# The order in which down rows are loaded between two expert passes

## Chip, cores and metric

The kernel runs on one core of one Trainium2 chip. The metric is the device time of one execution in microseconds (us); lower is better. Times of before are the median of three runs.

## What is computed

A decoder trunk of two layers over 256 tokens of width 1024, in float32. Each layer has a mixer (SSD and sparse attention), a cross attention and a mixture of experts; the change touches the last only. Each token picks one of 4 groups and in it 2 of 8 experts; an expert is a SwiGLU of width 256.

```python
for g in range(MOE_GROUPS):                       # 4 groups of 8 experts
    hid = (jax.nn.silu(jnp.einsum('nd,edf->nef', t, w_gate_e[g]))
           * jnp.einsum('nd,edf->nef', t, w_up_e[g]))
    hid = hid * combine[:, g, :, None].astype(hid.dtype)
    out = out + jnp.einsum('nef,efd->nd', hid, w_down_e[g]).astype(F32)
```

Each group has 8 MB of gate, 8 MB of up and 8 MB of down weights, so a layer's experts are 96 MB, read from HBM once when four passes do.

## The kernel before

The experts of a group are worked in one **pass** over 32 slots for each expert; the kernel makes one pass for each group and more when an expert has more than 32 tokens. In the run shown there are four passes in each layer. Three stand in the program one by one (`PLAIN = 3`), the rest in a loop. A pass has two **blocks** (`NB = 2`) of 4 experts. For one block SP loads a gate part and an up part (4 MB each) into the ring `wring`, and two parts of down rows (2 MB each), the first and the second half of the expert's width.

The buffers: the ring holds one gate part (two slots) and one up part (two slots). The down rows have four buffers, `drows`: block 0 uses `xs` and `scr`, block 1 uses `qq` and `ga`. The second pass is an exception: the first down part of its block 0 is loaded into `mix_rows` long before (line 744), so that this pass doesn't use `xs`.

All these loads are issued by SP, in program order, each behind the wait that says that its buffer is free. `up` (line 673) waits on `gu_s`, which TensorE counts up when it has used a gate or up part. `down` (line 663) waits for the same buffer's last use: for a first part on `dn_s`, counted when TensorE has used the first rows of a block, for a second part on `ds_s`, counted when a block's down sum is ready. Both begin with a credit of one pass. `experts` (line 682) issues a pass in the order gate, up, down, down for each block; `down_ahead` names parts that were issued earlier. `opening=True` is the first pass, whose loads have an order of their own.

TensorE works a pass in `expert_pass` (line 1221): gather the tokens' columns (matmuls at line 1203), then for each block the gate and up matmuls (line 1263, 64 each, behind a wait for the part's landing), two transposes of the hidden layer (line 1288), the down matmuls (line 1306, behind waits for the down rows), and the scatter back to the tokens (line 1323). Transposes of the slots' weights stand between gate and up of block 0 (line 1281). The gather of the second pass is done inside the first (`early_rows`), that of the third and fourth stands at the pass's beginning, behind the scatter of the pass before and a selection by VectorE (line 2127).

Of the kernel before, what the change touches and what calls it, by code (L numbers as in the profile page):

```python
# [236 lines left out]
NB = E // BE  # L237
# [7 lines left out]
PLAIN = 3  # L245


def last_job(c):

    (st, i) = CHUNKS[c]  # L250
    if st[0] in SEVEN:
        return JOB[(st, PRODUCTS[-1])]
    return JOB[(st, 1 if JOBS_OF[st[0]][0] == 2 else 0)]
# [22 lines left out]
def trunk(nc, x, mem, w_in, w_ssd_o, w_attn_o, w_out, w_cq, w_ckv, w_co, w_group, w_router,  # L276
          w_gate, w_up, w_down, params, consts, gain_final, out):
    with ExitStack() as ctx:
# [3 lines left out]
        def sem(name):  # L282
            return ctx.enter_context(nc.semaphore(name))
# [243 lines left out]
        dn_s = sem("down_first_rows_used")  # L527
# [9 lines left out]
        def filled(eng, l, job):  # L537

            eng.wait_ge(filled_s, l * NJ + job + 1)

        def drained(eng, l, job):

            eng.wait_ge(drained_s[OWNER[job]], l * DRAINS[OWNER[job]] + RANK[job])
# [12 lines left out]
        def settle(eng):  # L556

            eng.nop(nofuse=True)
# [17 lines left out]
        def group_of(engine, i):  # L576

            return number(engine, bass.ds(i, 1), 0, G - 1)
# [15 lines left out]
        def _(sp):  # L594
# [7 lines left out]
            def rows(w, a, b):  # L602

                return w.rearrange("(c p) n -> p c n", p=P)[:, :, a:b]
# [37 lines left out]
            def save_acum(l):  # L642

                drained(sp, l, JOB[(("acumT",), 0)])
                settle(sp)
                sp.dma_start(acum_rows[l].rearrange("t h s -> h t s"), acum_turned).then_inc(ac_saved, 16)
# [13 lines left out]
                row = acum_rows[l, t, g * HG:(g + 1) * HG, :].rearrange("h s -> (h s)")  # L660
                sp.dma_start(mm_[:, (n + 1) % 2, :], bc(row, 0, P)).then_inc(dec_in[n % 2], 16)

            def down(l, u, g, b, i):

                if i == 0:
                    sp.wait_ge(dn_s, u * NB + (b + 1))
                else:
                    sp.wait_ge(ds_s, u * (2 * NB) + (2 * b + 2))
                settle(sp)
                src = w_down[l, g, b * BE:(b + 1) * BE].rearrange("j (k p) n -> p k j n", p=P)  # L670
                sp.dma_start(drows[2 * b + i][:, :, :], src[:, i]).then_inc(d_in_sem[2 * b + i], 16)

            def up(l, u, g, b, i, first=0):

                filled(sp, l, last_job(NCH - W_SLOTS + 2 * i + 1))
                settle(sp)
                sp.wait_ge(gu_s, u * (PARTS * NB) + (PARTS * b + i + 1))
                settle(sp)
                src = (w_gate, w_up)[i][l, g, b * BE:(b + 1) * BE].rearrange("j (p k) n -> p j (k n)", p=P)
                sp.dma_start(up_part[i][:, first:BE, :], src[:, first:BE, :]).then_inc(up_part_in[i], 16)  # L680

            def experts(l, u, g, down_ahead=(), opening=False):

                for b in range(NB):
                    for i in range(PARTS):
                        if opening and b == 0 and i == 1:

                            sp.wait_ge(gu_s, u * (PARTS * NB) + (i + 1))
                            settle(sp)
                            src = w_up[l, g, 0:BE].rearrange("j (p k) n -> p j (k n)", p=P)  # L690
                            for half, got in enumerate((up_half_in, up_part_in[i])):
                                filled(sp, l, last_job(NCH - PARTS + half))
                                settle(sp)
                                js = slice(half * (BE // 2) + 1 - half, (half + 1) * (BE // 2))
                                if half:
                                    sp.dma_start(up_part[i][:, js, :], src[:, js, :]).then_inc(got, 16)
                                    continue
                                after = w_up[l, g, BE].rearrange("(p k) n -> p (k n)", p=P)
                                sp.dma_start(up_part[i][:, 0, :], after).then_inc(up_next_in, 16)
                                sp.dma_start(up_part[i][:, js, :], src[:, js, :]).then_inc(got, 16)  # L700
                            down(l, u, g, 1, 0)
                            filled(sp, l, JOB[(("router", 1), 0)])
                            settle(sp)
                            after = w_gate[l, g, BE].rearrange("(p k) n -> p (k n)", p=P)
                            sp.dma_start(gate_ahead, after).then_inc(gate_ahead_in, 16)
                            continue
                        if opening and b == 1 and i == 0:

                            src = w_gate[l, g, BE:2 * BE].rearrange("j (p k) n -> p j (k n)", p=P)
                            for half, got in enumerate((gate_half_in, up_part_in[i])):  # L710
                                if half == 0:
                                    sp.wait_ge(gate_half_used, l + 1)
                                else:
                                    sp.wait_ge(gu_s, u * (PARTS * NB) + (PARTS * b + i + 1))
                                settle(sp)
                                ks = slice(half * (KC // 2) * F, (half + 1) * (KC // 2) * F)
                                sp.dma_start(up_part[i][:, 1:BE, ks], src[:, 1:BE, ks]).then_inc(got, 16)
                            continue

                        if not (opening and b == 0):  # L720
                            up(l, u, g, b, i, first=int(opening))
                    for i in range(2):
                        if (b, i) not in down_ahead:
                            down(l, u, g, b, i)

            before = 0
            for l in range(DEPTH):
                sp.wait_ge(prm_used, l + 1)
                settle(sp)
                sp.dma_start(prm[:, :], params[l]).then_inc(prm_in, 16)  # L730
                z0 = CHUNK[(("z", 0), 0)]
                ahead_of = {z0 + 2: (0,), z0 + 4: (1, 2), z0 + 5: (3, 4), z0 + 6: (5, 6), z0 + 7: (7,)}
                for c in range(NCH):
                    if c == CHUNK[(("xbc", 4), 0)]:
                        save_acum(l)
                    for n in ahead_of.get(c, ()):
                        acum_to_all(l, n)
                    chunk(l, c, before)
                    if c == CHUNK[(("cq", 0), 0)]:

                        filled(sp, l, JOB[(("memT", 3), 0)])
                        settle(sp)
                        src = w_down[l, 1, 0:BE].rearrange("j (k p) n -> p k j n", p=P)
                        sp.dma_start(mix_rows, src[:, 0]).then_inc(mix_in, 16)

                        drained(sp, l, JOB[(GATES[3], 4)])
                        settle(sp)
                        sp.dma_start(rw[:, :, 0:G], rows(w_group[l], 0, G)).then_inc(router_in, 16)
                        sp.dma_start(rw[:, :, G:G + G * E], rows(w_router[l], 0, G * E)).then_inc(router_in, 16)

                filled(sp, l, last_job(CHUNK[(("cv", 1), 0)]))
                settle(sp)
                sp.dma_start(up_ahead, w_up[l, 0, 0].rearrange("(p k) n -> p (k n)", p=P)).then_inc(up_ahead_in, 16)
                filled(sp, l, last_job(CHUNK[(("cq", 1), 0)]))
                settle(sp)
                down(l, before, 0, 0, 0)
                up(l, before, 0, 0, 0)
                filled(sp, l, JOB[(("xpv", 3), 0)])
                settle(sp)
                drained(sp, l, JOB[(("cq", 1), 4)])  # L760
                settle(sp)
                down(l, before, 0, 0, 1)
                down(l, before, 0, 1, 1)
                experts(l, before, 0, down_ahead=[(0, 0), (0, 1), (1, 0), (1, 1)], opening=True)
                down(l, before + 1, 1, 0, 1)
                for i in range(1, PLAIN):
                    experts(l, before + i, i, down_ahead=[(0, 0), (0, 1)] if i == 1 else [])
                if l == DEPTH - 1:

                    sp.wait_ge(dn_s, (before + 2) * NB + 1)  # L770
                    settle(sp)
                    sp.dma_start(fgain, gain_final).then_inc(fin_in, 16)
                total, after = passes(sp, SP, l)
                with sp.Fori(PLAIN, total) as i:
                    experts(l, before + i, group_of(SP, i))
                before = after
# [1539 lines left out]
```

## Time and profile before

| | us |
|---|---|
| median of three runs | 1497.14 |
| lowest, highest | 1496.86, 1499.22 |
| profiled execution, its time | 1496.66 |
| its span in the trace | 1494.9 |
| TensorE busy (matmuls) | 1376.9 |
| VectorE busy | 842.3 |
| ScalarE busy | 383.5 |

The profile is of one execution. Times in its rows count from the span's start. "Idle" is the time for which an engine stood ahead of an instruction, with the instruction or the transfer that ended it. A matmul row gives the line, the output and the operands' names, the number of instructions, and the idle time in brackets. SPq is SP's queue of DMA issues.

### The profile page before, as it was taken

To read this page: it belongs to the slowest core of one execution; us is meant where nothing else is said; L and a number is where in the kernel's file an instruction comes from. 1 tells how busy PE (TensorE), PEld (TensorE's weight loads), DVE (VectorE), ACT (ScalarE), POOL (GpSimd) and SP (SyncE) were. 2 spreads that over 40 slices of the span, in tenths; PEclk is the share of its full clock that TensorE was granted. 3 is DMA by queue.
4 is the path that set the end of the run, shared out by engine and by line. 5 is a ranking of instruction groups with operands and counts; after the bars stand their busy time and mean duration, and the time that the engine had idled before them with its cause. 6 is when DMAs were issued, how large, how long until landed. Compare 5 with 4: busy or idle time off the path is not lost.

```text
span 1494.9 us, 23994 instructions
## 1 busy us (share of the span) xinstructions
PE 1376.9 (92%) x9670; PEld 1095.7 (73%) x9670; DVE 842.3 (56%) x1605; ACT 383.5 (26%) x867; POOL 70.1 (5%) x65
## 2 busy tenths in 40 slices
PE   8999999999999999767699999999999999978674
PEld 7888888899999654424288888889999996534241
DVE  5477878796875342112265878787958653322022
ACT  2222567421111111001122235576111021111001
POOL 0000420000000000000000014100000000000000
PEclk9999999999999999989999999999999999998998
DMA  9434443353663789999963455433346646999996
GB/s 318 164 119 178 169 156 113 114 197 114 226 229 111 312 352 390 417 415 417 389 223 124 159 183 173 152 114 127 128 149 214 217 187 266 395 389 415 418 417 245
DMA packets 119102, 358.56 MB, mean 240 GB/s; under 512 B 12112, under 2 KB 14544, under 8 KB 103376
## 3 DMA queue, kind: packets, MB, share of 16 engines
q1 hardware_dynamic: 118448, 354.93, 62.6%
q8 instruction: 78, 1.28, 0.4%
q0 software_dynamic: 544, 2.10, 0.4%
q14 instruction: 32, 0.26, 0.1%
HBM read 355.89 MB, written 1.11 MB: 239 GB/s over the span
## 4 chain that ended last, share of the span: by engine, by line
PE 79%; DMA 16%; DVE 2%; issue 1%; SPq 0%; ACT 0%; DVEq 0%; POOL 0%; POOLq 0%; ACTq 0%
PE bank L920 21%; PE bank L923 18%; PE bank L889 13%; DMA ga<-in_w_down_e 11%; DMA wring<-in_w_up_e 5%; PE bank L870 5%; PE bank L1263 5%; PE bank L1203 4%; PE bank L844 3%; PE bank L1040 2%; PE bank L1323 2%; PE bank L1306 1%; PE bank L1129 1%; PE bank L1116 1%; PE bank L1065 1%
## 5 line engine op out<-in xcount | busy, mean ns | idle before, releaser
L889 PE MATMUL bank<-hT,wring 128*128 128x256 f32 x896 | 196.2, 380 | 0.0
L889 PEld LDWEIGHTS bank<-hT,wring 128*128 128x128 f32 x896 | 169.3, 190 | 23.9 <-issue 0.7
L1263 PE MATMUL bank<-wring,big 128*32 128x256 f32 x1472 | 100.7, 421 | 34.7 <-DMA wring<-in_w_up_e 19.9
L2220 DVE TENSOR_TENSOR h<-bank,h 128x512 f32<-128x512 f32 x64 | 44.3, 692 | 116.7 <-PE bank L1323 116.7
L1263 PEld LDWEIGHTS bank<-wring,big 128*32 128x32 f32 x1472 | 50.2, 121 | 76.0 <-DMA wring<-in_w_up_e 22.1
L1816 DVE SCALAR_TENSOR_TENSOR scr<-bank,prm,scr 128x255 f32<-128x255 f32 (+1 forms) x144 | 62.7, 477 | 46.8 <-ACT scr L1389 44.0
L2211 DVE TENSOR_TENSOR big<-bank,big 128x256 f32<-128x256 f32 x16 | 6.8, 425 | 143.9 <-ACT big L1555 143.9
L920 PE MATMUL bank<-hT,wring 128*128 128x128 f32 x736 | 86.9, 276 | 0.8 <-DVE btok L1673 0.8
L920 PEld LDWEIGHTS bank<-hT,wring 128*128 128x128 f32 x736 | 84.2, 192 | 3.4 <-issue 2.1
L1203 PE MATMUL bank<-big,xn 128*128 128x256 f32 x256 | 72.5, 439 | 12.5 <-DVE big L2127 12.3
L1354 ACT ACTIVATE ga<-bank 128x256 f32<-128x256 f32 x48 | 18.4, 384 | 247.6 <-PE bank L920 173.0
L1203 PEld LDWEIGHTS bank<-big,xn 128*128 128x128 f32 x256 | 65.5, 335 | 22.0 <-DVE big L2127 16.0
L920 PE MATMUL bank<-big,wring 128*128 128x128 f32 x704 | 80.9, 275 | 0.0
L920 PEld LDWEIGHTS bank<-big,wring 128*128 128x128 f32 x704 | 79.9, 192 | 0.1
L923 PE MATMUL bank<-wring,hT 128*128 128x256 f32 x336 | 77.1, 379 | 0.0
L923 PE MATMUL bank<-wring,xn 128*128 128x256 f32 x320 | 72.3, 379 | 0.0
L923 PEld LDWEIGHTS bank<-wring,hT 128*128 128x128 f32 x336 | 63.5, 190 | 11.0 <-issue 2.9
L923 PEld LDWEIGHTS bank<-wring,xn 128*128 128x128 f32 x320 | 60.6, 190 | 11.6 <-issue 3.8
L1323 PE MATMUL bank<-big 128*128 128x512 f32 x128 | 62.2, 618 | 0.1
L1643 DVE TENSOR_TENSOR wring<-wring 128x1024 f32<-128x1024 f32 (+1 forms) x44 | 59.6, 1354 | 1.2
L870 PE MATMUL bank<-wring,qq 128*128 128x512 f32 x128 | 56.9, 595 | 0.0
L1555 ACT ACTIVATE big<-bank 128x256 f32<-128x256 f32 x16 | 6.2, 385 | 192.4 <-PE bank L1263 192.4
(370 smaller groups left out, 2333.6 us busy)
## 6 DMA issues: line engine op xcount, KB each, us to landing
wring<-in_w_in SPq DMA_DIRECT2D x68, 1024.0 KB, 7.2
wring<-in_w_gate_e SPq DMA_DIRECT2D x14, 4096.0 KB, 18.1
wring<-in_w_up_e SPq DMA_DIRECT2D x12, 4096.0 KB, 23.6
wring<-in_w_ssd_o SPq DMA_DIRECT2D x16, 1024.0 KB, 6.2
wring<-in_w_ckv SPq DMA_DIRECT2D x16, 1024.0 KB, 7.3
scr<-in_w_down_e SPq DMA_DIRECT2D x8, 2048.0 KB, 22.6
ga<-in_w_down_e SPq DMA_DIRECT2D x8, 2048.0 KB, 29.2
qq<-in_w_down_e SPq DMA_DIRECT2D x8, 2048.0 KB, 24.7
```

What stands on the lines that cost most here:

```text
L844: ins = nc.tensor.transpose(b[:, i * P:(i + 1) * P], src, ident)
L870: ins = nc.tensor.matmul(bank[bank_of(job)][:, 0:width], src[:, k, t * P:(t + 1) * P], wring[:, SLOT[c], k, 0:width], start=i == 0, stop=i ...
L889: ins = nc.tensor.matmul(bank[bank_of(job)][:, i * SEQ:(i + 1) * SEQ], wring[:, SLOT[c], k, m:m + P], src[:, k, :], start=n == 0, stop=n = ...
L920: ins = nc.tensor.matmul(b[:, i * P:(i + 1) * P], w[:, j, i * P:(i + 1) * P], x[:, j, :], start=j == 0, stop=j == k - 1)
L923: ins = nc.tensor.matmul(b[:, 0:HALF_W], x[:, j, :], w[:, j, :], start=j == 0, stop=j == k - 1)
L1040: ins = nc.tensor.matmul(bank[bank_of(job)][:, i * SP_:(i + 1) * SP_], mm_[:, (n + 1) % 2, i * P:(i + 1) * P], xdt[:, n % 2, i * SP_:(i + ...
L1203: return nc.tensor.matmul(bank[banks[c // 2]][:, (c % 2) * E * S:(c % 2 + 1) * E * S], xn_eighth[:, k, c, :], sel[:, k, :], start=start, s ...
L1263: ins = nc.tensor.matmul(bank[b][j * S:(j + 1) * S, i * F:(i + 1) * F], x[:, k, e:e + S], w[:, k * F:(k + 1) * F], start=k == 0, stop=k == ...
L1323: nc.tensor.matmul(bank[6 + n][:, :], selT[:, b, k * P:(k + 1) * P], yg[:, n * NCOL:(n + 1) * NCOL], start=True, stop=True).then_inc(sct_s, 1)
L1643: V.tensor_tensor(out, a, b, ALU.subtract).then_inc(wsum_rdy, 1)
L1816: ins = V.scalar_tensor_tensor(conv[:, m % 2, i, k:SEQ], b[:, i * SEQ:(i + 1) * SEQ - k], prm[:, w:w + 1], conv[:, m % 2, i, k:SEQ], ALU.m ...
L2220: V.tensor_tensor(hh, bank[6 + n][:, :], hh, ALU.add).then_inc(add_s, 1)
```

## The change

Two things change in SP's order, in both layers. The third pass's first down part (`xs`) is issued right behind the second pass's `scr`, ahead of the second pass's gate and up loads; it waits only until the first pass has used `xs`, as the second pass doesn't use that buffer (`unused_since`). And the second pass's two down parts of block 1 (`qq`, `ga`) are issued ahead of that block's gate and up parts (`rows_first`), and not behind them. The third pass then doesn't issue `xs` any more. Nothing changes on the other engines, and each load has the same size and the same buffer as before.

```diff
-            def down(l, u, g, b, i):
-
-                if i == 0:
+            def down(l, u, g, b, i, unused_since=None):
+
+                if unused_since is not None:
+                    sp.wait_ge(dn_s, unused_since * NB + (b + 1))
+                elif i == 0:
                     sp.wait_ge(dn_s, u * NB + (b + 1))
...
-            def experts(l, u, g, down_ahead=(), opening=False):
+            def experts(l, u, g, down_ahead=(), opening=False, rows_first=False):
 
                 for b in range(NB):
+                    if rows_first and b == 1:
+                        for i in range(2):
+                            down(l, u, g, b, i)
                     for i in range(PARTS):
...
                     for i in range(2):
-                        if (b, i) not in down_ahead:
+                        if (b, i) not in down_ahead and not (rows_first and b == 1):
                             down(l, u, g, b, i)
...
                 down(l, before + 1, 1, 0, 1)
-                for i in range(1, PLAIN):
-                    experts(l, before + i, i, down_ahead=[(0, 0), (0, 1)] if i == 1 else [])
+                down(l, before + 2, 2, 0, 0, unused_since=before + 1)
+                experts(l, before + 1, 1, down_ahead=[(0, 0), (0, 1)], rows_first=True)
+                experts(l, before + 2, 2, down_ahead=[(0, 0)])
```

## Rows read from the trace of the kernel before

**Rows 1.** The page: its head, and GB/s moved in 40 equal slices.

```profile
span 1494.9 us, 23994 instructions
...
GB/s 318 164 119 178 169 156 113 114 197 114 226 229 111 312 352 390 417 415 417 389 223 124 159 183 173 152 114 127 128 149 214 217 187 266 395 389 415 418 417 245
```

**Rows 2.** The chain of waits, transfers: start (issue), us to landing, what.

```profile
566.71 17.52 DMA wring<-in_w_up_e
...
707.30 30.25 DMA ga<-in_w_down_e
...
1306.16 17.71 DMA wring<-in_w_up_e
1328.71 28.20 DMA ga<-in_w_down_e
...
1445.55 32.96 DMA ga<-in_w_down_e
```

**Rows 3.** Timeline of SP's issues, first layer: start, us, line, transfer.

```profile
551.59 0.37 SPq L671 DMA_DIRECT2D scr<-in_w_down_e  x1
559.01 0.37 SPq L680 DMA_DIRECT2D wring<-in_w_gate_e  x1
...
583.11 0.37 SPq L680 DMA_DIRECT2D wring<-in_w_gate_e  x1
...
613.35 0.45 SPq L671 DMA_DIRECT2D xs<-in_w_down_e  x1
...
636.62 0.37 SPq L680 DMA_DIRECT2D wring<-in_w_gate_e  x1
```

**Rows 4.** DMA view, gate loads issued at 559.01 and 583.11: KB, us to landing.

```profile
wring<-in_w_gate_e SPq DMA_DIRECT2D x1, 4096.0 KB, 15.3
...
wring<-in_w_gate_e SPq DMA_DIRECT2D x1, 4096.0 KB, 12.4
```

**Rows 5.** Windows: length, busy by engine, granted clock, DMA share, GB/s.

```profile
580.00:584.00 4.00, 3.58 (x60) 1.98 (x52) 1.27 (x4) 0.00 (x0) 0.00 (x0) 1.00 0.55 227
584.00:588.00 4.00, 3.66 (x64) 1.98 (x64) 0.31 (x1) 0.00 (x1) 0.00 (x0) 1.00 1.00 356
...
1320.00:1324.00 4.00, 3.37 (x60) 1.86 (x56) 1.41 (x3) 0.00 (x0) 0.00 (x0) 1.00 0.59 197
1324.00:1328.00 4.00, 3.58 (x64) 1.89 (x64) 0.02 (x1) 0.35 (x1) 0.00 (x0) 1.00 0.85 336
```

**Rows 6.** TensorE's timeline: start, us, line, operands, count, idle before and what ended it.

```profile
573.68 1.90 PE L1306 MATMUL bank<-ga,big 128*32 128x512 f32 x16
...
579.33 3.66 PE L1263 MATMUL bank<-wring,hT 128*32 128x256 f32 x64
...
607.03 5.73 PE L1263 MATMUL bank<-wring,hT 128*32 128x256 f32 x64 [6.17 <-DMA wring<-in_w_up_e]
...
617.26 1.92 PE L1306 MATMUL bank<-ga,big 128*32 128x512 f32 x16 [0.69 <-DMA ga<-in_w_down_e]
...
624.87 8.05 PE L1203 MATMUL bank<-big,xn 128*128 128x256 f32 x32 [1.86 <-DVE big L2127]
...
657.29 6.19 PE L1263 MATMUL bank<-wring,big 128*32 128x256 f32 x64 [4.19 <-DMA wring<-in_w_gate_e]
667.21 6.35 PE L1263 MATMUL bank<-wring,big 128*32 128x256 f32 x64 [3.73 <-DMA wring<-in_w_up_e]
...
1364.64 9.51 PE L1203 MATMUL bank<-big,xn 128*128 128x256 f32 x32 [1.86 <-DVE big L2127]
...
1397.04 4.97 PE L1263 MATMUL bank<-wring,big 128*32 128x256 f32 x64 [4.20 <-DMA wring<-in_w_gate_e]
1406.98 5.12 PE L1263 MATMUL bank<-wring,big 128*32 128x256 f32 x64 [4.96 <-DMA wring<-in_w_up_e]
```

## Prediction

> **What bounds the kernel now.** I read the page first, then the chain of waits, then the expert stretch of each layer: SP's issues, TensorE's timeline and the windows of the DMA engines.
>
> The page gives a span of 1494.9 us and a line of GB/s by slices [rows 1]. That line is low in the mixer parts and stands at 389 to 418 in slices 16 to 20 and 35 to 39: the expert passes of the two layers. There the chain of waits consists of transfers with short pieces of TensorE between them, and in both layers its last long piece is a load of `ga`, the last down rows of the fourth pass [rows 2]. So from the second pass on the time is set by the DMA queue. All weight loads go through SP's one queue, and they land in the order of issue. Two prices follow from that order. 4 MB take 9.95 us: TensorE waits for a gate part until 657.29 and for the next up part until 667.21, in the second layer until 1397.04 and 1406.98 [rows 6]. 2 MB take 5.1 us: the second pass's last up part lets TensorE go at 607.03, and 4 MB of down rows later it goes on at 617.26 [rows 6].
>
> While the queue is full, only two things change the time: an emptiness of the queue that is closed, or one that is opened. The windows show one in each layer. In 580 to 588 us the engines moved 227 and then 356 GB/s where full windows of this stretch show some 420, and in 1320 to 1328 us 197 and 336 [rows 5]: missing are 1.8 + 0.6 = 2.4 us and 2.1 + 0.8 = 2.9 us. The reason stands in SP's timeline: the second pass's second gate part is issued at 583.11, when TensorE has used the first one [rows 3], and TensorE came to that first one only at 579.33 [rows 6], although it had landed at 559.01 + 15.3 = 574.3 [rows 3, 4]. SP sat at that gate wait with nothing else that it was allowed to issue, while the queue ran dry.
>
> **The change, part by part.** Bytes, transfers and compute are the same; three of the transfers of each layer move forward in SP's order.
>
> Part one: the third pass's `xs` (2 MB) goes from 613.35 to right behind the `scr` load at 551.59 [rows 3]. Its own wait is for an earlier matmul of the same block than the one that `scr` waits for, so it is over by then and the next gate load, which waits until 559.01, is not held up. Everything behind it in the queue is 5.1 us later. The second pass's first gate part lands at 574.3 + 5.1 = 579.4, just when TensorE gets to it (579.33): cost about 0.1 us. The first up part lands at 584.23 + 5.1 = 589.3 [rows 2]. That makes TensorE wait some 5 us, but behind it the queue is full, so this wait costs nothing by itself.
>
> Part two: the second pass's `qq` and `ga` go ahead of its second gate part. Their waits are for the first pass's last down matmuls, which end at 573.68 + 1.90 = 575.6 [rows 6]. Queued behind them on SP are the second gate part (its own wait ends at 583.11 anyway) and the second up part: neither is issued later through these waits. So 4 MB are in the queue before the old emptiness, and it closes. New landings: `qq` and `ga` until 589.3 + 10.2 = 599.5, gate 609.45, up 619.4. With the same content (xs added) the old order was done at 617.26 + 5.1 = 622.4. **Gain: 2.9 us**, a little over the windows' 2.4. In the second layer up landed at 1306.16 + 17.71 = 1323.9 and `ga` at 1328.71 + 28.20 = 1356.9 [rows 2]: new 1323.9 + 5.1 + 10.2 + 19.9 = 1359.1 against 1362.0, again 2.9.
>
> Part three, what is late next. Before, the up part was followed by 10.2 us of down rows, so the queue had 35 us of work behind it: `qq`, `ga`, gate, up, and then `xs` and `scr`. Now the up part is the last of its pass, and behind it come only gate (9.95), up (9.95) and `scr` (5.1) = 25.0 us. The load after that is the third pass's second gate part, and it must wait until TensorE has used the third pass's first gate part. Between lies the second pass's whole end. From the rows: the up matmuls took 5.73 (607.03 to 612.76) and the gate load was issued at 636.62, so 23.86 us later, of which 0.69 was a wait for `ga` that now falls away: 23.2 [rows 3, 6]. It holds the hidden layer, the down and scatter matmuls, a wait of 1.86 and the gather of 8.05; the second layer's gather took 9.51, which makes it 24.7 [rows 6]. I take the middle, 23.9. From issue to landing on an empty queue is 12.4, as at 583.11 [rows 3, 4].
>
> How long the up matmuls take depends on the granted clock. After a wait for a transfer the same 64 matmuls took 4.97, 5.12, 5.73, 6.19 and 6.35 us, without one 3.66 [rows 6]. Here they come after two long waits (the gate part at 609.45, with TensorE through at about 603, and then the up part), so I take 5.7.
>
> The third pass's second gate part then lands at 619.4 + 5.7 + 23.9 + 12.4 = 661.4; a queue without a gap would bring it at 619.4 + 25.0 + 9.95 = 654.35, so a new emptiness of 7.05 us opens. Before it was 657.29 [rows 6]: **4.1 us later**. In the second layer 1359.1 + 42.0 = 1401.1 against 1397.04 [rows 6]: **4.1 us later**. From there on issues and waits are in the old order: the two groups of loads left are queued as before, and the whole rest moves with the last `ga`. The later wait of TensorE for the second gate part is gone (it is through the first block about 1 us after the landing), which gives back nothing as the queue is behind it.
>
> Sum: 1496.66 (the profiled execution) + 4.1 + 4.1 = 1504.9. That execution lies 0.5 under the median of 1497.14, so the median would be 1505.3; I predict 1505.0. Bounds: with 3.66 for the up matmuls and 23.2 behind them each layer is 1.3 us later, in all 1499.3; with 6.35 and 24.7 it is 5.5, in all 1507.7.
>
> **The rivals.**
>
> First, the same mechanism with TensorE at its full level throughout: 39.3 us from the up landing to the gate landing, against 34.95 that the queue covers. New emptiness 4.3, old one 2.9: 1499.3, which nobody could tell from no change. For it speaks that in the first layer the chain behind the matmuls really took 23.2; against it that every one of the five waited-for groups ran slow.
>
> Second, on the other side: no new emptiness, and both old ones closed: 1496.66 - 2 x 2.9 = 1490.9. It decides from the point where the chain from the up landing to the gate landing is no longer than 34.95 us, that is, if the gather came earlier or if gate, up, `scr` and gate took 39.3 us or longer instead of 34.95, which means 14.7 MB at 374 GB/s or less. Against it: slices of 415 to 418 GB/s through the passes [rows 1], and a gather that stands behind the scatter in TensorE's own order.
>
> The Trainium skill (DMA: Bandwidth & Descriptors, Bandwidth) says that for transfers between HBM and SBUF the HBM share of a core binds, at about 358 GB/s. By that the boundary's loads would last an estimated 41 us and this second rival would be the result. The trace does not agree: 415 to 418 GB/s in its full slices [rows 1].
>
> Third, the change doesn't do what it says: `xs` or `qq` is held by its wait, or the queue is never full enough, and the order comes out as before: 1497.1. Against it stand the two times worked out above, 551.59 and 575.6, both ahead of the gate issue that follows.
>
> **How the numbers follow.** Forecast 0.70, full clock 0.16, no new emptiness 0.09, no effect 0.05. A measurement of this kernel can tell about 0.2% (3 us) from no change. Slower by more (above 1500.1) is the forecast: 0.70. Within 0.2% are the first and the third rival: 0.21. Faster is the second: 0.09. The range takes in the forecast's bounds, shifted to the median at the top, and the first rival at the bottom: 1498.5 to 1508.5; it leaves out the second and third rival and some tails.
>
> **What the profile of the changed kernel would show.** Right: `xs` issued at about 552, `qq` and `ga` at about 574 and 576, ahead of a gate load at about 583; full windows in 580 to 588; TensorE waiting for the second pass's second gate part until about 609 and for its up part until about 619; then a stretch of some 7 us with low DMA share at about 642 to 650 and 1382 to 1389, ended by a gate issue at about 649 and 1389. Each layer's end about 4 us later, with the third pass's second block and the whole fourth pass unchanged in themselves. Wrong: if that gate issue comes before about 642, the second pass's end was shorter than read here; if the up part lands well before 619, the landings are not in the order of issue; if the last `ga` of a layer moves by another amount than the third pass's second gate part, there is a gap in the fourth pass that I do not see.

## The result and the profile after

| | us |
|---|---|
| before, median | 1497.0 (1496.4 to 1499.2, 4 runs) |
| changed, median | 1506.8 (1505.1 to 1509.2, 4 runs) |
| ratio, 95% interval | 1.0066 (1.0053 to 1.0079) |
| profiled execution before, changed | 1496.66, 1505.07 |
| its span before, changed | 1494.9, 1503.2 |

The kernel became slower by 9.8 us at the median and by 8.4 us between the two profiled executions. The prediction was 1505.0, with a range of 1498.5 to 1508.5.

The page of the changed kernel, head and GB/s by 40 slices, the lines that answer to [rows 1]:

```profile
span 1503.2 us, 23995 instructions
...
GB/s 319 160 126 169 168 161 112 110 194 113 224 228 138 283 395 417 402 340 417 390 228 138 143 182 183 141 113 141 113 179 217 219 190 266 404 418 351 388 418 243
```

In each expert stretch one slice has fallen out of the full row: 340 in the first (415 before), 351 in the second. That is one place in each layer where the queue stood empty. SP's issues of the first layer (start, us, line, transfer), which answer to [rows 3], show where:

```profile
551.90 0.46 SPq L673 DMA_DIRECT2D xs<-in_w_down_e  x1
558.87 0.37 SPq L682 DMA_DIRECT2D wring<-in_w_gate_e  x1
...
573.86 0.37 SPq L673 DMA_DIRECT2D qq<-in_w_down_e  x1
575.57 0.37 SPq L673 DMA_DIRECT2D ga<-in_w_down_e  x1
582.99 1.86 SPq L682 DMA_DIRECT2D wring<-in_w_gate_e  x1
...
615.35 0.37 SPq L682 DMA_DIRECT2D wring<-in_w_gate_e  x1
...
625.86 0.45 SPq L673 DMA_DIRECT2D scr<-in_w_down_e  x1
648.24 0.37 SPq L682 DMA_DIRECT2D wring<-in_w_gate_e  x1
...
1391.51 0.37 SPq L682 DMA_DIRECT2D wring<-in_w_gate_e  x1
```

The three moved loads are issued early, at 551.9, 573.9 and 575.6. From 625.86 on SP has nothing that it may issue, until TensorE has used the third pass's first gate part at 648.24; before, that issue came at 636.62. The last row is the same issue in the second layer. The windows (length, busy time by engine, granted clock, DMA share, GB/s), which answer to [rows 5]:

```profile
580.00:584.00 4.00, 3.46 (x60) 1.86 (x51) 1.27 (x4) 0.00 (x0) 0.00 (x0) 1.00 1.01 422
584.00:588.00 4.00, 0.00 (x0) 0.00 (x0) 0.19 (x1) 0.00 (x0) 0.00 (x0) 0.89 1.00 407
...
612.00:616.00 4.00, 3.22 (x39) 1.25 (x28) 0.00 (x0) 0.00 (x0) 0.00 (x0) 0.70 0.96 393
616.00:620.00 4.00, 1.33 (x16) 0.65 (x20) 0.00 (x0) 0.00 (x0) 0.00 (x0) 0.73 0.93 332
...
640.00:644.00 4.00, 4.00 (x18) 4.00 (x18) 0.87 (x2) 0.84 (x2) 0.00 (x0) 1.00 0.73 296
644.00:648.00 4.00, 4.00 (x67) 2.21 (x65) 0.00 (x0) 0.84 (x2) 0.00 (x0) 1.00 0.03 8
648.00:652.00 4.00, 4.00 (x72) 2.39 (x68) 0.69 (x1) 0.00 (x0) 0.00 (x0) 1.00 0.66 221
...
1384.00:1388.00 4.00, 4.00 (x23) 3.69 (x26) 0.88 (x2) 0.99 (x3) 0.00 (x0) 1.00 0.36 146
1388.00:1392.00 4.00, 4.00 (x72) 2.31 (x68) 0.00 (x0) 0.69 (x2) 0.00 (x0) 1.00 0.02 4
1392.00:1396.00 4.00, 3.58 (x64) 1.90 (x64) 0.69 (x1) 0.35 (x1) 0.00 (x0) 1.00 0.84 291
```

The old gap at 580 to 588 is closed. The new one is in 640 to 652: against 420 GB/s the three windows miss 1.2 + 3.9 + 1.9 = 7.0 us, and in the second layer 2.6 + 4.0 + 1.2 = 7.8 us. While the queue is empty TensorE is busy without a pause: it works the gather and the first gate part for which the next load has to wait.

TensorE's timeline (start, us, line, operands, count, idle before and what ended it), which answers to [rows 6]:

```profile
588.63 6.27 PE L1269 MATMUL bank<-wring,hT 128*32 128x256 f32 x64 [5.17 <-DMA wring<-in_w_up_e]
...
618.66 6.60 PE L1269 MATMUL bank<-wring,hT 128*32 128x256 f32 x64 [3.44 <-DMA wring<-in_w_up_e]
...
636.48 8.05 PE L1209 MATMUL bank<-big,xn 128*128 128x256 f32 x32 [1.86 <-DVE big L2133]
...
671.80 5.65 PE L1269 MATMUL bank<-wring,big 128*32 128x256 f32 x64 [6.57 <-DMA wring<-in_w_up_e]
...
1361.70 5.35 PE L1269 MATMUL bank<-wring,hT 128*32 128x256 f32 x64 [4.63 <-DMA wring<-in_w_up_e]
...
1378.33 9.49 PE L1209 MATMUL bank<-big,xn 128*128 128x256 f32 x32 [1.86 <-DVE big L2133]
...
1415.24 5.98 PE L1269 MATMUL bank<-wring,big 128*32 128x256 f32 x64 [6.73 <-DMA wring<-in_w_up_e]
```

From the landing of the second pass's last up part to the issue of the third pass's second gate part are 648.24 - 618.66 = 29.6 us, and 1391.51 - 1361.70 = 29.8 in the second layer. The third pass's second up part starts at 671.80 and 1415.24, where it was 667.21 and 1406.98 before.

In the chain of waits, which answers to [rows 2], the rows by which the difference adds up:

```profile
711.17 31.00 DMA ga<-in_w_down_e
...
1309.35 22.18 DMA wring<-in_w_up_e
...
1454.57 32.22 DMA ga<-in_w_down_e
```

The first layer's last `ga` lands at 742.2 (737.6 before), the second layer's issue of the up part comes at 1309.35 (1306.16), the last `ga` lands at 1486.8 (1478.5). So the first layer's experts cost 4.6 us, the mixer between them gave back 1.4, and the second layer's experts cost 5.1: 8.3 us of span.

### The profile page after: what moved, and what is told of

The parts are those of the page before. It is cut to its first block, busy times and chain, and to the rows that moved or that the text cites. A ratio compares the mean times of both kernels' runs of the same rounds, so it can differ in the third digit from the quotient of the medians.

```text
span 1503.2 us, 23995 instructions
## 1 busy us (share of the span) xinstructions
PE 1381.1 (92%) x9670; PEld 1097.2 (73%) x9670; DVE 841.7 (56%) x1605; ACT 382.7 (25%) x867; POOL 70.0 (5%) x65
## 4 chain that ended last, share of the span: by engine, by line
PE 81%; DMA 15%; DVE 2%; issue 1%; ACT 1%; SPq 0%; DVEq 0%; POOL 0%; POOLq 0%; ACTq 0%
PE bank L926 21%; PE bank L929 18%; PE bank L895 13%; DMA ga<-in_w_down_e 8%; DMA wring<-in_w_up_e 6%; PE bank L1269 5%; PE bank L876 5%; PE bank L1209 4%; PE bank L850 3%; PE bank L1329 2%; PE bank L1046 2%; PE bank L1312 1%; PE bank L1135 1%; PE bank L1122 1%; PE bank L1071 1%
## 5 line engine op out<-in xcount | busy, mean ns | idle before, releaser
L895 PEld LDWEIGHTS bank<-hT,wring 128*128 128x128 f32 x896 | 169.3, 190 | 23.9 <-issue 0.7
L1269 PE MATMUL bank<-wring,hT 128*32 128x256 f32 x512 | 42.4, 504 | 28.6 <-DMA wring<-in_w_up_e 18.4
## 6 DMA issues: line engine op xcount, KB each, us to landing
ga<-in_w_down_e SPq DMA_DIRECT2D x8, 2048.0 KB, 25.8
```

The source lines that it names most:

```text
L895: ins = nc.tensor.matmul(bank[bank_of(job)][:, i * SEQ:(i + 1) * SEQ], wring[:, SLOT[c], k, m:m + P], src[:, k, :], start=n == 0, stop=n = ...
L1269: ins = nc.tensor.matmul(bank[b][j * S:(j + 1) * S, i * F:(i + 1) * F], x[:, k, e:e + S], w[:, k * F:(k + 1) * F], start=k == 0, stop=k == ...
```

## The experiments

The theory is that of the prediction: behind the second pass's last up part the queue holds too little to last until TensorE lets the next gate load go. Rivals are named in each expectation; the main one is that the early `xs`, which makes TensorE wait 5 us longer for the second pass's first up part, is itself the cost. Ratios are to the kernel before on the same chip.

| kernel | median us | ratio, 95% interval |
|---|---|---|
| before, beside the first four | 1496.8 | |
| changed, again | 1506.6 | 1.0069 (1.0054 to 1.0085) |
| rows first alone | 1498.9 | 1.0014 (1.0005 to 1.0023) |
| early `xs` alone | 1494.7 | 0.9988 (0.9979 to 0.9997) |
| changed, with a filler | 1508.9 | 1.0082 (1.0067 to 1.0098) |
| before, beside the last four | 1496.8 | |
| changed, half a gather | 1502.2 | 1.0032 (1.0020 to 1.0044) |
| before, half a gather | 1496.9 | 1.0000 (0.9991 to 1.0009) |
| changed, clock kept up | 1503.4 | 1.0041 (1.0027 to 1.0055) |
| early `xs`, clock kept up | 1493.6 | 0.9977 (0.9967 to 0.9987) |

**The changed kernel again.** 

> The changed kernel once more, beside the others on the same chip: 1505 to 1509 by every theory.

1506.6: the same difference on this chip.

**The early `xs` alone.**

```diff
-                experts(l, before + 1, 1, down_ahead=[(0, 0), (0, 1)], rows_first=True)
+                experts(l, before + 1, 1, down_ahead=[(0, 0), (0, 1)])
```

> The third pass's `xs` is issued behind `scr`; the second pass's `qq` and `ga` stay behind its second up part. Theory (the queue is too short behind the second pass's last up part): TensorE waits some 5 us for the second pass's first up part as in the changed kernel, which costs nothing. The old emptiness closes, as 2 MB more are in the queue when the second gate part is issued at 583. Behind the last up part lie 35.2 us of loads again, so no new emptiness opens. The third pass's second gate part lands at about 654, 2.9 to 3.4 earlier than before, the same in the second layer: 1490 to 1492. Rival (the early `xs` costs its 5.1 us in each layer through that wait): 1505 to 1508, as the changed kernel.

Measured 1494.7, faster than before by 2.1 us and faster than the changed kernel by 11.9. The rival falls: TensorE waits for the up part here too, and longer. From the first layer, TensorE and SP:

```profile
591.43 6.48 PE L1269 MATMUL bank<-wring,hT 128*32 128x256 f32 x64 [6.75 <-DMA wring<-in_w_up_e]
...
612.07 3.66 PE L1269 MATMUL bank<-wring,hT 128*32 128x256 f32 x64 [1.22 <-DMA wring<-in_w_up_e]
...
629.88 9.51 PE L1209 MATMUL bank<-big,xn 128*128 128x256 f32 x32 [1.87 <-DVE big L2133]
```

```profile
598.04 0.37 SPq L682 DMA_DIRECT2D wring<-in_w_up_e  x1
...
643.09 0.37 SPq L682 DMA_DIRECT2D wring<-in_w_gate_e  x1
```

The wait of 6.75 us is there and the kernel is still the faster one. But 5 to 7 us had been expected and 2.1 were measured. Two issues come too late, one in each layer. In the first layer it is the second up part: it is issued at 598.04, behind up matmuls of 6.48 us and 3.3 us before the load ahead of it lands at 601.3. In the second layer it is the third pass's second gate part: it is issued at 1380.15, behind a gather of some 9.5 us and 2.5 us before the last queued load lands. Windows of two us, columns as above:

```profile
596.00:598.00 2.00, 1.91 (x24) 0.71 (x16) 0.00 (x0) 0.01 (x1) 0.00 (x0) 0.70 0.80 336
598.00:600.00 2.00, 0.64 (x6) 0.36 (x10) 0.42 (x1) 0.75 (x2) 0.00 (x0) 1.00 0.65 156
...
1380.00:1382.00 2.00, 2.00 (x36) 1.32 (x36) 0.69 (x1) 0.00 (x0) 0.00 (x0) 1.00 0.75 227
```

Against 420 GB/s 1.7 us are lost in the first layer and 1.1 in the second (with the 387 GB/s of the window behind the last row). The first layer's issue at 643.09 came 4.1 us before the last queued load landed, and no window there is under 408 GB/s. The expectation speaks of 35.2 us behind the up part "again"; before, it was 40.3 us (607.03 to 647.35, when TensorE gets the third pass's `scr`). The early `xs` has taken 5.1 us of this reserve.

**Rows first alone.**

```diff
-                down(l, before + 2, 2, 0, 0, unused_since=before + 1)
...
-                experts(l, before + 2, 2, down_ahead=[(0, 0)])
+                experts(l, before + 2, 2)
```

> The second pass's `qq` and `ga` go ahead of its second gate part; `xs` stays where it was before, behind the third pass's up part. Theory (the queue is too short behind the second pass's last up part): the old emptiness at 580 to 588 us closes, the last up part of the second pass lands at about 613.6, 5.1 earlier than in the changed kernel, and behind it lie 30.1 us of loads instead of 25.0. The chain from that landing to the issue of the third pass's second gate part was 29.6 and 29.8 us in the changed kernel; issue at about 643.2, landing at about 655.6 against 657.3 before: an emptiness of 2 to 3 us is left, and the kernel is 1 to 4 us faster than before, 1493 to 1496. Rival (what costs is the early `xs`, which makes TensorE wait 5 us for the second pass's first up part): without it only the gain of the closed emptiness is left, 2 x 2.9 us: 1491.

Measured 1498.9, 2.1 us slower than before; 1 to 4 faster had been expected, a miss. The rival, 1491, is farther off. Its two up landings and the gate issue that follows, TensorE and SP, then the windows at that issue:

```profile
585.89 3.66 PE L1268 MATMUL bank<-wring,hT 128*32 128x256 f32 x64 [2.21 <-DMA wring<-in_w_up_e]
...
615.94 6.52 PE L1268 MATMUL bank<-wring,hT 128*32 128x256 f32 x64 [3.55 <-DMA wring<-in_w_up_e]
```

```profile
645.38 0.37 SPq L682 DMA_DIRECT2D wring<-in_w_gate_e  x1
```

```profile
644.00:646.00 2.00, 2.00 (x32) 1.09 (x28) 0.11 (x1) 0.00 (x0) 0.00 (x0) 1.00 0.48 186
646.00:648.00 2.00, 2.00 (x44) 1.20 (x40) 0.58 (x1) 0.00 (x0) 0.00 (x0) 1.00 0.61 166
```

The chain is 29.4 us, as in the changed kernel, and the gap of 2 to 3 us is there: 2.3 us in the two windows, 2.7 in the second layer. Two things went against the expectation.

The up landing is 615.94 where 613.6 had been expected (614.3 by the prediction's own steps), but that is not the closed gap. The first up part, which stands ahead of the moved rows, landed at 585.89 already, 1.6 us later than before (584.27), and so did a load issued at 546.18, long before the moved ones: it took 14.6 us to land, 13.0 before. Over the ten profiles this time varies from 11.8 to 14.6 us, and the order is the same in all of them up to there. From 585.89 on the landings follow by the prediction's prices: 10.2 and two times 9.95 us make 616.0. In the second layer, where this delay is absent (1308.02 to 1325.93 for the first up part, 1306.16 to 1323.9 before), the last up part lands at 1355.99, and the prices give 1356.0.

The second thing is in both layers. From the gate issue at 645.38 to the start of the third pass's second up part at 669.18 are 23.8 us, where 12.4 and 9.95 had been counted. The section on the prediction comes back to it.

So the order of the down rows ahead of the gate gains nothing by itself. How much it costs isn't settled: the median is 2.1 us slower, but of the 2.4 us by which this profile's span is longer 1.6 are the early delay. The early `xs` makes it worse only together with it, as it takes another 5.1 us of work from behind the up part. Early `xs` alone -2.1, rows first alone +2.1, both +9.8: the two do not add, which a cost of either load by itself can't explain and the length of the queue behind the up part can (40.3 us of loads before, then 35.2, 30.1 and 25.0).

**A filler.**

```diff
...
+                    if filler and b == 0:
+                        sp.wait_ge(dn_s, u * NB + 1)
+                        settle(sp)
+                        src = w_down[l, 1, 0:BE].rearrange("j (k p) n -> p k j n", p=P)
+                        sp.dma_start(mix_rows, src[:, 0]).then_inc(fill_in, 16)
```

> The changed kernel with a load that nothing needs: 2 MB of down rows go into `mix_rows` (free by then) right behind the third pass's `scr`, where the new emptiness is. Theory (the queue is empty there for some 7 us since the next gate load is not yet issued): 5.1 us of transfer cost nothing, or at most 1 us in each layer: 1505 to 1509. Rival (the bytes in the queue set the time throughout, and the change costs by their order alone): 5.1 us more in each layer, 1517.

Measured 1508.9, 2.3 us above the changed kernel beside it; 10.2 if the bytes counted. In the first layer SP and TensorE:

```profile
627.54 0.45 SPq L738 DMA_DIRECT2D mix<-in_w_down_e  x1
650.81 0.37 SPq L683 DMA_DIRECT2D wring<-in_w_gate_e  x1
```

```profile
637.60 9.50 PE L1218 MATMUL bank<-big,xn 128*128 128x256 f32 x32 [1.86 <-DVE big L2142]
```

4 MB more in the two layers went through the gap almost for nothing. Of the rest, 1.45 us can be the slower gather of this profile (9.50 against 8.05); whether the filler itself cost anything isn't settled.

**Half a gather, in either order.** The same edit in both kernels, in the third pass only:

```diff
-                    gather(GATHER, c, 0, True, False)
-                    ins = gather(GATHER, c, 1, False, True)
+                    ins = gather(GATHER, c, 0, True, halved)
+                    if not halved:
+                        ins = gather(GATHER, c, 1, False, True)
```

> The changed kernel with half of the third pass's gather left out (16 of 32 matmuls in each layer; the columns of the second 128 tokens are not added, so this part of the computation is missing). It shortens TensorE's way from the second pass's last up part to the third pass's first gate matmuls by 4.0 (8.05 halved) to 4.7 us (9.49 halved). Theory (the new emptiness lasts until TensorE has come to that gate part): the next gate load is issued 3.5 to 4.7 us earlier in each layer, and the time falls by 7 to 9 us from the changed kernel's 1506.6: 1498 to 1500. Rival (the order costs through the later up parts of the second pass, ahead of this place): 1506 to 1507.

> The same half of the third pass's gather left out of the kernel before, so the same part of the computation is missing. Theory: there 35 us of loads stand behind the second pass's last up part, the queue is never empty at this place, and 4 us less on TensorE change nothing: 1496 to 1497.5. Rival (TensorE's work counts in this stretch in any order): 1488 to 1489.

In the kernel before nothing changes (1496.9 against 1496.8). In the changed kernel the time falls by 4.5 us, 1506.6 to 1502.2. This is the direct test: the same piece of TensorE's work is free in one order and on the path in the other. From the last up landing to the gate issue, TensorE and SP, first layer, then second:

```profile
621.59 6.18 PE L1270 MATMUL bank<-wring,hT 128*32 128x256 f32 x64 [3.87 <-DMA wring<-in_w_up_e]
...
638.98 5.65 PE L1209 MATMUL bank<-big,xn 128*128 128x256 f32 x16 [1.86 <-DVE big L2134]
...
1364.40 5.13 PE L1270 MATMUL bank<-wring,hT 128*32 128x256 f32 x64 [5.00 <-DMA wring<-in_w_up_e]
```

```profile
648.34 0.37 SPq L682 DMA_DIRECT2D wring<-in_w_gate_e  x1
...
1390.20 0.37 SPq L682 DMA_DIRECT2D wring<-in_w_gate_e  x1
```

The chain is 26.8 and 25.8 us where the changed kernel has 29.6 and 29.8. That the issue at 648.34 is no earlier than the changed kernel's 648.24 is due to this execution, the slowest of its six (1504.07): its up part landed 2.9 us later. The gain was less than the 7 to 9 us expected. Sixteen matmuls took 5.65 us, more than half of 8.05: 353 ns for each where 32 took 252. The granted clock was 1.00 when they began (638 to 640), then 0.60 and 0.55 in the next four us; in the changed kernel's 8.05 it was 1.00 throughout. Why 6.8 us less in the two chains gave only 4.5 at the median isn't shown.

**The clock kept up.** The changed kernel with unused transposes in the waits of the second pass's block 1:

```diff
...
+                        if early_rows and b == 1:
+                            for _ in range(KEEP[i]):
+                                nc.tensor.transpose(bank[3][:, 2 * P:3 * P], cst[:, 0:P], ident)
```

> The changed kernel with unused transposes on TensorE in the second pass's two waits of block 1 (38 ahead of the gate part, 48 ahead of the up part; 0.12 us each, so 4.5 and 5.6 us, beside waits that are as long). Theory: the granted clock stays at its full level, the 64 up matmuls take 3.66 us instead of 6.6 and 5.35, perhaps the second layer's gather 8.05 instead of 9.5; the third pass's second gate load is issued 2.9 us earlier in the first layer and 1.7 to 3.1 in the second: 1500.5 to 1502. Rival (the clock in this stretch doesn't matter, as the queue sets the time): 1506.6.

Measured 1503.4: 3.2 us below the changed kernel, where 4.6 to 6 had been expected. TensorE, first layer, then second:

```profile
620.06 3.66 PE L1273 MATMUL bank<-wring,hT 128*32 128x256 f32 x64 [0.87 <-DMA wring<-in_w_up_e]
...
634.92 9.49 PE L1210 MATMUL bank<-big,xn 128*128 128x256 f32 x32 [1.87 <-DVE big L2137]
...
1363.29 3.66 PE L1273 MATMUL bank<-wring,hT 128*32 128x256 f32 x64 [0.86 <-DMA wring<-in_w_up_e]
...
1378.23 8.02 PE L1210 MATMUL bank<-big,xn 128*128 128x256 f32 x32 [1.86 <-DVE big L2137]
```

The up matmuls take 3.66 in both layers, and the granted clock is 1.00 in every window from 604 to 624. In the first the gather now ran at 9.49, which gave 1.4 of it back. So the clock is part of the cost, and with TensorE at the full level in these waits the gap stays.

**Early `xs`, clock kept up.** The two places without reserve in the kernel with the early `xs` alone:

```diff
...
+                        if early_rows and b == 0 and i == 1:
+                            keep_up(44)
...
+                        if early_rows and b and k:
+                            keep_up(20)
```

> The kernel with the early `xs` alone, whose two places without reserve are the issue of the second pass's second up part (behind up matmuls of 6.48 us at the lower clock) and of the third pass's second gate part (behind a gather of 9.5 us at the lower clock): some 1.7 us and 1.1 us of emptiness in the two layers. Here 44 unused transposes stand in the wait for the second pass's first up part and 20 in the one for its last down part. Theory: the clock stays up, both issues come 1.5 to 2.8 us earlier and the rest of the emptiness closes: 1491.5 to 1493. Rival (the early `xs` alone costs something else): 1494.7, as without the transposes.

Measured 1493.6, the fastest of all, just above the 1491.5 to 1493 expected. Against the early `xs` alone the difference is 1.1 us and the two intervals overlap, so what the transposes gained isn't clear of noise; against the kernel before it is 0.23%, clear of no change. Its first layer, TensorE:

```profile
589.21 3.66 PE L1276 MATMUL bank<-wring,hT 128*32 128x256 f32 x64
...
627.97 8.05 PE L1209 MATMUL bank<-big,xn 128*128 128x256 f32 x32 [1.86 <-DVE big L2142]
...
654.06 3.66 PE L1276 MATMUL bank<-wring,big 128*32 128x256 f32 x64 [0.94 <-DMA wring<-in_w_gate_e]
```

The third pass's second gate part starts at 654.06, 3.2 earlier than before: here the gain that the prediction saw in the closed gap is there in full. In the second layer it is not: the same issue comes 3.3 us before the last queued load lands, and the window of 1380 to 1384 us shows 301 GB/s, 1.1 us lost.

## Why the prediction was right, and where its sizes were off

**What bounds.** Right: the same piece of gather is worth nothing in the old order and 4.5 us in the new one, so the queue set the time before and TensorE's path to the next gate use sets part of it now.

**Part one, the early `xs`.** Right that it costs nothing by the wait that it makes: 5.17 us of waiting are in the timeline, and the kernel with this part alone is faster than before. The 0.1 us for the gate part ahead of it held in the profile of the change; in later ones TensorE waited up to 1.5 us there, which is not in the chain of waits either.

**Part two, the closed gap.** Right that it closes, and the price of 2.9 us in each layer held within a us: the last up part landed at 618.66, forecast 619.4, and at 619.73 in the other profile of the changed kernel. What is too simple is the picture of a queue that is either full or empty. How long before the landing of the last queued load the next one is issued goes with what the engines lose (landings by the DMA view, losses against 420 GB/s):

| kernel, issue | ahead of that landing | lost |
|---|---|---|
| before, 636.62 | 10.7 us | none |
| early `xs`, 643.09 | 4.1 | none |
| early `xs` with clock kept up, second layer, 1380.45 | 3.3 | 1.1 us |
| changed, 615.35 | 3.3 | 1.1 |
| early `xs`, second layer, 1380.15 | 2.5 | 1.1 |
| rows first, 645.38 | 1.3 | 2.3 |
| before, old gap, 583.11 | 1.1 | 2.4 |
| changed, 648.24 | 3.2 behind it | 7.0 |

The 1.1 us at 615.35 in the changed kernel (windows 612 to 620) cost nothing there, as the next gate issue waits for TensorE anyway.

**Part three, the new gap.** Right in place, cause and size: 5.7 + 23.9 = 29.6 us forecast from the up landing to the gate issue, 29.6 and 29.8 measured. The gap was forecast by landings: 34.95 us behind the up part with a full queue, 42.0 with the gap, 7.05 of difference. Measured are 42.4 and 42.2, so 7.5 and 7.3, and by the windows 7.0 and 7.8. That the chain agrees so closely is in part luck: in the first layer the up matmuls were longer (6.60) and the rest shorter (23.0), in the second the other way (5.35 and 24.5, with a gather of 9.49). One sum is wrong: "35 us of work" behind the up part in the kernel before. `qq`, `ga`, gate, up, `xs` and `scr` are 40.3 us by the prediction's own prices, and 40.3 in the trace. The forecast doesn't use it, but two of the expectations repeat it, and so the 5.1 us that the early `xs` takes from this reserve were not seen.

**From the gap to the end.** 4.1 us were forecast in each layer, 4.6 and 5.1 measured. The gate part itself landed 3.9 and 3.7 us later than before (in the second layer less the 3.2 us by which the layer's loads came later). What was mis-sized is the load behind it: the prediction let the whole rest move with the gate part, so with an up part 9.95 us behind, as in a full queue. In the changed kernel the DMA view gives 12.9 us to landing for the issue at 648.24 and 12.4 for the one at 1391.51. Beside it, a row from the chain of waits of the kernel before:

```profile
588.05 18.94 DMA wring<-in_w_up_e
```

The gate part landed at 648.24 + 12.9 = 661.1 and the up part at 671.80, 10.7 us behind; in the second layer 1391.51 + 12.4 = 1403.9 and 1415.24, 11.3 behind. That is 0.7 and 1.4 us more than 9.95. It could have been read beforehand: the load behind the gate part of 583.11 landed at 588.05 + 18.94 = 607.0, 11.5 us after that gate part's 583.11 + 12.4 = 595.5 [rows 3, 4]. The first layer's last `ga` moved by the same 4.6 us as the up part, so the fourth pass added nothing, as forecast.

**What was not in the sum.** 1.4 us were given back between the two layers. In the profile of before the first 16 transposes of the second layer took 3.45 us at a granted clock of 0.60, in the changed one 1.94 at 1.00. It is not the change's: over the ten profiles they took 1.94 us in six and 2.36 to 3.56 in four, and both orders are in both groups. So it is luck that the forecast of the profiled execution, 1504.9, came so near to 1505.07: 1.5 us too little in the layers and 1.4 given back between them. It may be one reason why the profiled difference, 8.4, is smaller than that of the medians, 9.8. The five runs with the clock kept up lie within 1.0 us, the first four of the change within 4.1, which fits with a clock on the changed kernel's path; that this is the whole of the spread was not tested.

**The rivals.** The first, with TensorE at its full level, fell at its condition: the up matmuls ran at 6.60 and 5.35. Even with the clock held there, the time is 1503.4, as the gather was not at its full speed in both layers and the queue's losses above remain. The second would have needed the chain to the gate landing to be 34.95 us or less, or the queue to last 39.3; the chain was 42.4 and 42.2, and gate, up and `scr` took 26.4 us (618.66 to 645.1) where 25.0 were counted. The third falls by SP's timeline.

## What to carry to other kernels

A load moved forward in a full queue gains nothing by itself; look at what then lies behind the load that others wait for. Count the microseconds of transfers that stay issued while the next issue waits for compute, and compare them with that compute's length from landing to release. A reserve of some us has to be left: in these runs 4.1 us were enough and 3.3 were not. The early load alone filled the old gap and won 0.12%, and moving the rows as well took away the reserve and lost 0.66%. A landing that is late for one consumer is harmless as long as the queue behind it is deep.

## What the runs showed of the hardware beyond that

- A 4 MB load issued to an empty or nearly empty queue landed 12.4 to 12.9 us after its issue, and the one behind it 10.7 to 11.5 us later (before and changed kernel, both layers), while in a full queue loads of this size land 9.9 apart.
- With 4 MB in flight and the next load issued 3.3 us ahead of their landing, the DMA engines lost 1.1 us (changed kernel, 612 to 620) and 1.7 us (early `xs`, 596 to 600); with 4.1 us (early `xs`, 640 to 656) they lost none.
- The same 32 gather matmuls took 8.05 or some 9.5 us at this place, depending on the granted clock while they ran: 1.00 throughout in the changed kernel's first layer, down to 0.50 in 1380 to 1382 in its second. Work that fills the waits of one stage did not decide what the next got (9.49 and 8.02 in the two layers of one execution).
